# Value products of seven sample sequences with the probabilities as stationary operand and the values moving as fp32r parts

### What does this kernel compute?

```python
def mla_attend_block(q_abs, q_rope, qpos, c, kr, r, kpos):
    s = (jnp.einsum('bqhr,bkr->bhqk', q_abs, c).astype(jnp.float32) * jnp.swapaxes(r, 1, 2)[:, :, None, :]
         + jnp.einsum('bqhd,bkd->bhqk', q_rope, kr).astype(jnp.float32))
    s = jnp.where(kpos[None, :] <= qpos[:, None], s * ATTN_SCALE, -jnp.inf)
    prob = jax.nn.softmax(s, axis=-1).astype(c.dtype)
    return jnp.einsum('bhqk,bkr->bqhr', prob, c)      # the value products; KV_RANK = 256
...
past_c = cache_latent[page_table].reshape(n_seq, past_len, KV_RANK)
```

### What was edited?

For sequences 0 to 6, GpSimd splits each page's values into a high part (an addition of a column of zeros, written as fp32r) and a low part (written over the page). ScalarE writes the high part of the transposed probabilities and VectorE the low part beside it, so that the stationary operand has 128 columns, 64 high and 64 low. TensorE then forms 18 products with 256 moving columns (`rows_mm`, after page 4), ScalarE takes the 128 x 256 result out of PSUM, and two fp32 products with a matrix that adds rows q and 64 + q (`fold_mm`, after page 5) bring it into the old layout. The page buffers are free, and loads into them may start, only after the fold. Two of the four units of the output weights' split move from the first sequence to behind the loop. Sequence 7 keeps the old products.

```diff
--- before.py
+++ after.py
@@ -170,6 +170,12 @@
         Cpg = [area(92.5, N_PAGES, KV_RANK), area(76.5, N_PAGES, KV_RANK)]
         KRpg = [area(100.5, N_PAGES, D_ROPE), area(102.5, N_PAGES, D_ROPE)]
         PT = area(104.5, 9, N_HEADS * DEC_SEQ)
+        Cpg_high = area(W_KB + 16, N_PAGES, KV_RANK, r=True)
+        Cpg_low = [area(k, N_PAGES, KV_RANK, r=True) for k in (92.5, 76.5)]
+        PTp2 = area(W_KB + 24, 9, 2 * N_HEADS * DEC_SEQ, r=True)
+        Cn_parts = (area(W_KB + 28.5, KV_RANK, r=True), area(W_KB + 29.5, KV_RANK, r=True))
+        Orows = area(W_KB + 30.5, KV_RANK)
+        fold = area(31.25, N_HEADS * DEC_SEQ)
         sjunk = area(84.5, N_HEADS, D_NOPE)
 
         at_raw = [W_KB + 8 * i for i in (4, 5, 0, 1, 2, 3, 6, 7, 8)]
@@ -516,22 +522,45 @@
                     pool.dma_start(KRpg[par][:, p, :], c_kr[bass.ds(page, 1)].rearrange("a p r -> (a p) r"))\
                         .then_inc(arrived, 16)
 
+            pool.wait_ge(w_used, 2)
+            nc.gpsimd.memset(Cn_parts[0].bitcast(f32), 0.0).then_inc(s_zero, 1)
+            pool.wait_ge(s_zero, 2)
+            nc.gpsimd.memset(Cn_parts[1].bitcast(f32), 0.0).then_inc(s_zero, 1)
+            pool.wait_ge(s_zero, 3)
+            nc.gpsimd.memset(PTp2[:, 8, :].bitcast(f32), 0.0).then_inc(s_zero, 1)
+            pool.wait_ge(s_zero, 4)
+            nc.gpsimd.tensor_copy(Cn_parts[0][0:NSMP, :], Cn[0:NSMP, 2, :]).then_inc(s_zero, 1)
+            pool.wait_ge(s_zero, 5)
+            nc.gpsimd.tensor_tensor(Cn_parts[1][0:NSMP, :], Cn[0:NSMP, 2, :], Cn_parts[0][0:NSMP, :].bitcast(f32), SUB)\
+                .then_inc(s_zero, 1)
             pool.wait_ge(qnT_done, 6)
             pool.wait_ge(qrT_done, 6)
             pool.wait_ge(kn_red, 3)
             load_pages(0, 0)
             pool.wait_ge(po_done, 16)
             load_pages(1, 1)
+
+            def split_values(b, par):
+                if not (isinstance(b, int) and b == 0):
+                    pool.wait_ge(so_mm, 2 * b)
+                pool.wait_ge(pg_tr, 8 * b + 8)
+                nc.gpsimd.tensor_tensor(Cpg_high, Cpg[par], K[:, C_EIDX:C_EIDX + 1].unsqueeze(2).to_broadcast([P, N_PAGES, KV_RANK]), ADD)\
+                    .then_inc(s_zero, 1)
+                pool.wait_ge(s_zero, 2 * b + 7)
+                nc.gpsimd.tensor_tensor(Cpg_low[par], Cpg[par], Cpg_high.bitcast(f32), SUB).then_inc(s_zero, 1)
+
+            split_values(0, 0)
             with pool.Fori(1, DEC_BATCH // 2) as i:
                 for par in range(2):
-                    pool.wait_ge(so_mm, 2 * i + par - 1)
+                    pool.wait_ge(so_mm, 2 * (2 * i + par - 1))
                     load_pages(2 * i + par, par)
+                    split_values(2 * i + par - 1, 1 - par)
...
@@ -764,6 +793,15 @@
                 A(cTp[0][:, :, p * P:(p + 1) * P], k[:, 0:2 * P].rearrange("p (r q) -> p r q", r=2), ACT.Copy)
                 A(krT[0:64, p * P:(p + 1) * P], k[0:64, 2 * P:3 * P], ACT.Copy).then_inc(pg_ev, 1)
 
+            def probs_high(b):
+                act.wait_ge(st_tr, b + 1)
+                A(PTp2[:, 0:8, 0:64], bank[6].rearrange("p (k q) -> p k q", k=8), ACT.Copy)
+                A(PTp2[0:64, 8, 0:64], bank[7][0:64, 0:64], ACT.Copy).then_inc(st_done, 1)
+
+            def evacuate_rows(b):
+                act.wait_ge(so_mm, 2 * b + 1)
+                A(Orows, bank[7][:, 256:512], ACT.Copy).then_inc(st_done, 1)
+
             def evacuate_probs(b):
                 act.wait_ge(st_tr, b + 1)
                 A(PT[:, 0:8, :], bank[6].rearrange("p (k q) -> p k q", k=8), ACT.Copy)
@@ -789,10 +827,12 @@
                         evacuate_page(b, p + 1)
                     if first or p:
                         key_squares(b, p, first and p == 0)
-                    if first and 2 <= p < 6:
+                    if first and 2 <= p < 4:
                         wo_high(p - 2)
                     if p == 2 and not first:
-                        evacuate_probs(b - 1)
+                        probs_high(b - 1)
+                    if p == 4 and not first:
+                        evacuate_rows(b - 1)
                 for n in range(3):
                     act.wait_ge(sb_mm, 3 * b + n + 1)
                     src = bank[n][0:64, :] if n < 2 else bank[5][0:64, 448:512]
@@ -812,7 +852,12 @@
 
             evacuate_page(0, 0)
             evacuate_page(0, 1)
+            act.wait_ge(s_zero, 6)
             over_sequences(act, seq_act)
+            act.wait_ge(so_mm, 2 * DEC_BATCH - 2)
+            wo_high(2)
+            wo_high(3)
+
             def high(e, q):
 
                 if q >= NU:
@@ -1252,13 +1297,18 @@
 
             def take_out(b):
 
-                dve.wait_ge(so_mm, b + 1)
+                dve.wait_ge(so_mm, 15 if is_last(b) else 2 * b + 2)
                 CP(OLTs[:, bass.ds(b, 1), :, :, :].rearrange("p a r h q -> p (a r h q)"), bank[7][:, 128:256])\
                     .then_inc(so_done, 1)
 
             def key_sums(b, p):
                 dve.wait_ge(kk_sq, 8 * b + p + 1)
                 RED(sks[:, p, :], sjunk, AX, ADD).then_inc(kk_red, 1)
+
+            def probs_low(b):
+                dve.wait_ge(st_done, 2 * b + 1)
+                TT(PTp2[:, 0:8, 64:128], bank[6].rearrange("p (k q) -> p k q", k=8), PTp2[:, 0:8, 0:64].bitcast(f32), SUB)
+                TT(PTp2[0:64, 8, 64:128], bank[7][0:64, 0:64], PTp2[0:64, 8, 0:64].bitcast(f32), SUB).then_inc(so_done, 1)
 
             def wo_low(u):
                 n, k = u // 2, u % 2 * 2
@@ -1281,9 +1331,11 @@
                         page_low(b, p + 1)
                     if first or p:
                         key_sums(b, p)
-                    if first and 3 <= p < 7:
+                    if first and 3 <= p < 5:
                         wo_low(p - 3)
-                    if p == 3 and not first:
+                    if p == 2 and not first:
+                        probs_low(b - 1)
+                    if p == 5 and not first:
                         take_out(b - 1)
                 dve.wait_ge(kk_red, 8 * b + 8)
                 k = sks[:, :, :].rearrange("p a h -> p (a h)")
@@ -1324,10 +1376,13 @@
             for h in range(N_HEADS):
                 dve.wait_ge(o_hi, h + 1)
                 TT(o_lo_p[:, h, :], bank[(h + 4) % 8][:, 0:SEQ], o_hi_p[h].bitcast(f32), SUB).then_inc(o_lo, 1)
+            TT(fold, ident[:, 0:64], ident[:, 64:128], ADD)
             page_low(0, 0)
             page_low(0, 1)
             over_sequences(dve, seq_dve)
             count[0] = seq_base + SEQ_LINKS * DEC_BATCH
+            wo_low(2)
+            wo_low(3)
             take_out(DEC_BATCH - 1)
             for h in range(N_HEADS):
                 dve.wait_ge(o_hi, N_HEADS + h + 1)
@@ -1831,12 +1886,30 @@
 
             def outputs_mm(b, par):
 
-                pe.wait_ge(st_done, b + 1)
+                pe.wait_ge(st_done, 2 * b + 1)
                 for r in range(2):
                     o = bank[7][:, 128 + r * 64:192 + r * 64]
                     for p in range(N_PAGES):
                         mm(o, Cpg[par][:, p, r * P:(r + 1) * P], PT[:, p, :], start=(p == 0), stop=False)
                     i = mm(o, Cn[0:64, 2, r * P:(r + 1) * P], PT[0:64, 8, :], start=False, stop=True)
+                i.then_inc(so_mm, 1)
+
+            def rows_mm(b, par):
+
+                pe.wait_ge(so_done, 2 * b + 1)
+                pe.wait_ge(s_zero, 2 * b + 8)
+                for p in range(N_PAGES + 1):
+                    for part in range(2):
+                        c = Cn_parts[part] if p == N_PAGES else (Cpg_high, Cpg_low[par])[part][:, p, :]
+                        i = mm(bank[7][:, 256:512], PTp2[:, p, :], c, start=(p == 0 and part == 0),
+                               stop=(p == N_PAGES and part == 1))
+                i.then_inc(so_mm, 1)
+
+            def fold_mm(b):
+
+                pe.wait_ge(st_done, 2 * b + 2)
+                for r in range(2):
+                    i = mm(bank[7][:, 128 + r * 64:192 + r * 64], Orows[:, r * P:(r + 1) * P], fold, start=True, stop=True)
                 i.then_inc(so_mm, 1)
 
             def seq_pe(b, par, kth, first):
@@ -1865,11 +1938,13 @@
                     i.then_inc(kk_mm, 1)
                     if p == 2 and not first:
                         probs_tr(b - 1)
-                    if p == 3 and not first:
-                        outputs_mm(b - 1, 1 - par)
+                    if p == 4 and not first:
+                        rows_mm(b - 1, 1 - par)
+                    if p == 5 and not first:
+                        fold_mm(b - 1)
                 pe.wait_ge(q_picked, b + 1)
                 if not first:
-                    pe.wait_ge(so_done, b)
+                    pe.wait_ge(so_done, 2 * b)
                 for n in range(2):
                     for r in range(2):
                         i = products(bank[6 + n][0:64, :], [x[:, r, :] for x in qabp],
@@ -1921,7 +1996,7 @@
             wo_products(4, (0, 1))
             outputs_mm(DEC_BATCH - 1, 1)
```

(8 more changed lines are left out.)

### Where does the old version spend its time?

The page is one execution under the profiler, slowest core; times in us unless marked ns, Lnnn a source line. Parts: engine busy times, 40 slices in busy tenths (PEclk is TensorE's granted clock), DMA queues, the critical chain, the costliest instruction groups (busy, mean ns, idle before and its releaser), DMA issues.

```text
span 1779.4 us, 24507 instructions
## 1 busy us (share of the span) xinstructions
PE 1687.0 (95%) x8758; PEld 1419.2 (80%) x8758; DVE 1243.8 (70%) x1621; ACT 960.0 (54%) x1195; POOL 83.4 (5%) x152
## 2 busy tenths in 40 slices
PE   7999999999988899999997999999999999999994
PEld 6798999999866767777775788888888888888883
DVE  5467365553567575556538988898898888898884
ACT  5343343432434454444423677776777777677772
POOL 0000000000001102211101000000000000000001
PEclk9999999999989999999998999999999999999997
DMA  8442443443341101110015799999998999999993
GB/s 315 138 132 94 142 142 143 144 143 123 113 151 31 31 4 45 42 29 29 30 59 214 274 350 376 352 378 350 366 377 336 384 345 380 346 378 350 379 369 111
DMA packets 73932, 377.81 MB, mean 212 GB/s; under 512 B 8528, under 2 KB 19040, under 8 KB 36800
## 3 DMA queue, kind: packets, MB, share of 16 engines
q1 hardware_dynamic: 64256, 351.82, 52.3%
q0 software_dynamic: 6720, 16.15, 2.9%
q10 hardware_dynamic: 2880, 8.83, 1.3%
HBM read 368.23 MB, written 8.54 MB: 212 GB/s over the span
## 4 chain that ended last, share of the span: by engine, by line
issue 47%; PE 39%; DVE 9%; ACT 2%; DMA 1%; POOL 0%; DVEq 0%; SPq 0%; POOLq 0%; ACTq 0%; PEldq 0%
PE bank L1562 11%; PE bank L1564 11%; PE bank L1563 11%; PE bank L1838 2%; DVE sks L1261 1%; ACT at L782 1%; PE bank L1758 1%; DVE rs_t L941 1%; DVE rs_t L942 0%; DVE st L1315 0%; DMA at<-in_w_in 0%; PE bank L1891 0%; PE bank L1783 0%; PE bank L1822 0%; PE bank L1805 0%
## 5 line engine op out<-in xcount | busy, mean ns | idle before, releaser
L1562 PE MATMUL bank<-at_r,at_r 128*128 128x512 f32 (+3 forms) x2076 | 758.8, 365 | 12.3 <-DVE at_r L1175 2.4
L1564 PE MATMUL bank<-at_r,at_r 128*128 128x512 f32 (+3 forms) x2076 | 748.6, 361 | 0.0
L1563 PE MATMUL bank<-at_r,at_r 128*128 128x512 f32 (+3 forms) x2076 | 748.3, 360 | 0.0
L1340 DVE TENSOR_TENSOR at_r<-at,at_r 128x2048 fp32r<-128x2048 f32 x264 | 597.1, 2289 | 78.8 <-ACT at_r L822 73.8
L822 ACT ACTIVATE at_r<-at 128x2048 fp32r<-128x2048 f32 x264 | 496.3, 1914 | 1.5 <-PE bank L1564 1.5
L1562 PEld LDWEIGHTS bank<-at_r,at_r 128*128 128x128 f32 (+1 forms) x2076 | 388.3, 187 | 66.5 <-DVE at_r L1340 4.6
L1564 PEld LDWEIGHTS bank<-at_r,at_r 128*128 128x128 f32 (+1 forms) x2076 | 388.2, 187 | 54.6
L1563 PEld LDWEIGHTS bank<-at_r,at_r 128*128 128x128 f32 (+1 forms) x2076 | 388.8, 187 | 50.3
L952 DVE TENSOR_TENSOR at_r<-at,at_r 128x2048 fp32r<-128x2048 f32 x56 | 128.1, 2289 | 102.0 <-ACT at_r L579 101.9
L579 ACT ACTIVATE at_r<-at 128x2048 fp32r<-128x2048 f32 x57 | 109.0, 1913 | 131.9 <-PE bank L1564 124.3
L1261 DVE TENSOR_REDUCE sks<-at 128x8 f32<-128x1024 f32 x64 | 77.8, 1216 | 79.1 <-ACT at L782 79.1
(11 more groups left out here) (315 smaller groups left out, 1343.8 us busy)
## 6 DMA issues: line engine op xcount, KB each, us to landing
at<-in_m_un SPq DMA_DIRECT2D x264, 1024.0 KB, 4.9
at<-in_d_gu SPq DMA_DIRECT2D x22, 1024.0 KB, 4.8
at<-in_w_in SPq DMA_DIRECT2D x16, 1024.0 KB, 6.3
at<-in_d_down SPq DMA_DIRECT2D x11, 1024.0 KB, 4.9
at<-in_w_out SPq DMA_DIRECT2D x8, 1024.0 KB, 4.9
at<-in_c_lat POOLq DMA_DIRECT2D x64, 128.0 KB, 2.3
at<-in_w_o SPq DMA_DIRECT2D x2, 2048.0 KB, 10.2
expert_rows<-at ACTq DMA_DIRECT2D x8, 512.0 KB, 8.8
```

Of the source, the lines that this page charges most:

```text
L1340: TT(low_part[raw_slot[q]], raw[raw_slot[q]], high_part[hi_slot[q]].bitcast(f32), SUB).then_inc(u_lo, 1)
L1562: mm(out, xh, wh, start=first, stop=False)
L1563: mm(out, xh, wl, start=False, stop=False)
L1564: return mm(out, xl, wh, start=False, stop=last)
```

### How long did it take before?

| what | value |
|---|---|
| time, median of 3 runs | 1778.08 us |
| span of the profiled execution | 1779.4 us |
| TensorE busy in the span | 1687.0 us (95%), granted clock 0.981 |
| VectorE, ScalarE, GpSimd busy | 70%, 54%, 5% |
| one sequence of the loop, 693 to 731 us: TensorE / VectorE / ScalarE / GpSimd busy | 37.2 / 21.9 / 16.3 / 8.6 of 38 us |
| the loop over the sequences, 660 to 918 us: granted clock of TensorE | 1.00 in every stretch |
| pitch of the fp32r products of 512 columns | 0.23 us |
| pitch of the pages of one sequence | 3.1 us |
| page load: issue to landing, 128 KB / 32 KB | 2.3 / 2.0 us |
| VectorE, TENSOR_TENSOR of 128x2048 with two inputs in SBUF | 2.29 us |

### Faster or slower?

Run time went up by 0.51%.

The kernel after took 1789.8 us (median of 5 runs, 1784.79 to 1791.27) against 1778.08 us: the record's ratio over the runs of both kernels is 1.0051, 95% interval 1.004 to 1.0063 (the two medians alone give 1.0066). It is slower by 0.5 to 0.7%. The profiled execution has a span of 1789.6 us, 10.2 us more than before.

What follows compares the result with a forecast made beforehand. The prediction took TensorE to set the pace in the loop over sequences (busy 37.2 of 38 us). From 1778 us it took 12 saved, added 5 for late loads and 16 for the held scaling: 1787 us, range 1766 to 1796.

Steps and rivals of the forecast that it cites:

- The saving: TensorE in the loop: a 4.48 us value block becomes 2.2 us of products plus 0.5 us fold, saving 12 us.
- The loads 0.9 us late: Page loads wait for the fold, land at 718.3 and use up 5.3 us of room: 5 us lost in six sequences.
- Splits of 4 us each: GpSimd's split operations follow the page-load issues from 723.1, taken as 4 us each, to about 731.5.
- The scaling held: VectorE's scaling of scores waits for GpSimd; TensorE waits 12 to 18 us more over six sequences; held likelier than not.
- the 0.4 us to spare: Slack between VectorE's scaling of the scores, at 728.75, and TensorE needing them at 729.94.
- The rival: No blocking of VectorE, loads just in time, the 12 us kept whole: 1766 us; faster by over 0.3% had chance 0.31.

### Why was the prediction right, and where its sizes were off?

The prediction said 1787 us, slower, because TensorE would save 12 us and lose more to late page loads and to a hold of VectorE by GpSimd. The kernel took 1789.8 us. The main cause is that hold: GpSimd's operation that makes the low part of the values (4.6 us) runs while VectorE must scale the scores of the same sequence, and the scaling then takes 3.1 us on average in six sequences (19.5 us for seven, of which one took 0.78) instead of 0.78 (it ends 0.58 us after GpSimd's operation, whenever that is). TensorE waits, and at times its clock falls behind the waits. With this one GpSimd operation cut to one column per page, which leaves out the low part of the values, the scaling took 0.78 us again and the kernel 1772.6 us, faster than before (ratio 0.9965); the seven sequences took 258.0 us instead of 275.5.

- *The saving: 1.75 us in each of seven sequences, 12 us.* Right: with both operations of the split cut to one column per page (so that the split of sequences 1 to 6 is left out) and the loads let go right after the 18 products, the kernel took 1762.2 us, and the seven sequences 13.4 us less than before. The new block takes 2.54 us instead of 4.48.
- *The loads 0.9 us late in six sequences, 5 us.* Right in its cause. It was 0.66 to 1.31 us in five sequences and 3.29 us in the sixth, where GpSimd paused 2.38 us between two issues; the kernel before has the same pause (2.40 us), and its slack hid it. Together 7.9 us. With the hold gone, letting the loads go earlier took another 6.2 us off the seven sequences (258.0 to 251.8).
- *Splits of 4 us each, from 0.5 us after the last issue.* The operations took 3.9 and 4.6 us and began right behind the last issue. The Trainium skill ("GPSIMD Engine Reference", section "3.1 Elementwise — side-by-side cycle accounting") gives 4497 ns for an addition of two inputs of 2048 fp32 elements on GpSimd; the low part's 4.6 us is close to it, the high part's, with one column of zeros as its second input, is shorter.
- *The scaling held, TensorE waiting 2 to 3 us more in each of six sequences, 16 us.* The mechanism was right, the size of the wait was not: 1.12 to 1.62 us in five sequences, 7.0 us, and 1.5 us in all for the low pages behind it. In the sixth the wait of 3.29 us for loads had covered it. The reason: waits in a row are not added. TensorE was already late by the wait for the loads when it came for the scores; both waits together are 2.2 to 2.4 us a sequence, which is what the prediction gave to the hold alone. Its own rows made the term smaller, too: two operations of 4 us from 723.1 end at 731.1, not 731.5, and with the 0.4 us to spare TensorE is 2.0 us late, 12 us in six sequences.
- *Nothing was said of the clock.* That was the missing term: after three of the waits TensorE ran at the lower clock level (0.50), and one less the granted clock, added up over the loop, is 6.8 us. The too large wait and the missing clock nearly cancel (16 against 7.0 + 1.5 + 6.8), which is why the sum came out right: that is luck.
- *The rival: no hold and loads in time, 1766 us.* That is about what the kernel with the split cut and the loads let go earlier took, 1762.2 us. The rival failed on its condition, not on its price.

Loads in time do not help as long as the hold stays. With the loads let go 3.6 us earlier and the split kept back until it met the scaling again, the kernel took 1804.0 us: TensorE arrived earlier, waited 2.6 to 2.9 us in one piece for the scaling in each of six sequences, and the clock fell behind every one of these waits (20.5 us by the same sum, and 3.4 us in sequence 0, whose split had moved as well and met another scaling; that made the kernel about 7 us longer by itself). Whether earlier loads with the split right behind them would miss the scaling was not run. In that kernel's rows such a split would have ended about 0.8 us before the scaling began (an estimate), so it may be the cheapest repair.

That not every operation of VectorE is held is read from the trace: in the same 4.6 us its reduce of 128x1024 took 1.20 us as always and a scaling of 64x1 its 0.15 us, while scalings of 64x1088 and 128x64 that otherwise take 0.78 and 0.20 us took 3.22 and, in the kernel of 1804 us, 4.55. The Trainium skill ("SBUF — State Buffer", section "Who interferes with whom") says that a tensor-scalar operation in its two-port mode and a GpSimd operation lock a shared pair of ports for a whole instruction and that a reduce does not take it; the rows of the reduce and of the long scalings agree with it. No run changed the form of the scaling alone, so that this is the reason is argued, not shown.

Left open: the part behind the loop, 2.1 us longer in the profile after. The granted clock is lower there for longer (11.9 us against 8.5 by the same sum), but just so in the kernel of 1762.2 us, where that part is only 0.2 us longer than before.

### What carries over to other kernels?

Work given to an idle engine is not free if it can hold a resource of an engine on the chain: list what the other engine does in that stretch, in which form, and who waits for it with how little slack (here 0.4 us). A wait for one cause can hide behind a wait for another, so removing one of the two may only lengthen the other, and the two are not added in a sum. And a wait of TensorE has a second price, the lower clock after it, which belongs in the sum.

### What did the runs show of the hardware that was not expected?

The clock went by how the waits fell, not by their sum alone. In the kernel of 1804.0 us six waits of 2.6 to 2.9 us in one piece lowered it six times, for about 7 us each (736 to 743 us); single waits of 3.01 and 3.29 us lowered it for about 3.4 us; pairs of 1.12 to 1.62 and 0.85 us lowered it in two sequences of five, for 6.8 and 3.4 us. Why two pairs did and three did not, the rows do not tell.

GpSimd seems to be held too: its high-part operation took 3.60 us where no operation of VectorE with two inputs in SBUF ran beside it, and 3.91 us where it began (681.64) while such an operation ran on VectorE (680.82 to 682.09). It took 4.14 us where the two overlapped by 0.68 us instead of 0.45. No run was made to test it.
